# Streaming-encoder trunk: head 1's weights loaded and used for two token blocks ahead of the third token block, gate transposes one group later

### What is the reference?

```python
# w_in: (2048, 14348); x_prompt (8, 2048, 2048), x_sample (8, 64, 2048): one batch element per core
def _project(x, w_in, fox_bf):
    z = einsum('btd,dn->btn', x, w_in)
    q, k, v, f, g_fox, b_gate, c_gate, h_in, g_conv, mq, g_mem = split(z, ...)
    # q, k, v: 12 heads x 128
    logf = log_sigmoid(f + fox_bf)                       # (B, T, 12)
    ...
def _fox_prompt(q, k, v, logf):                          # per head
    cum = cumsum(logf, axis=1)
    s = q @ k.T * 128 ** -0.5 + cum[t] - cum[s]          # causal
    return softmax(s) @ v                                # later times silu(g_fox), then projected
# k, v, logf are outputs too; the conv branch, the memory branch, the merge gates,
# the output projection and the layer norm follow and are not touched
```

### Which lines change?

The load of head 1's k, q and g weights moves from behind all of x to between x1 and x2, in two halves. After block 1, three groups of head 1 are computed: k of blocks 0 and 1 and q of block 0. The gate group of head 0, block 3, moves ahead of the transposes of the forget logits. The groups k of block 2, g of block 0 and k of block 3 of head 1 stand in the later prologue; before, k of blocks 0, 1 and 2 stood there, and q and g of block 0 and k of block 3 were fill in head 0's attention.

```diff
--- before.py
+++ after.py
@@ -451,13 +451,15 @@
         load_vw(0, g, g + 1, S.dmasem(f"v0g{g}"))
         load_x(0, g, g + 1, S.dmasem(f"x0g{g}"))
         load_kw(0, g, g + 1, S.dmasem(f"k0g{g}"))
-    for tb in (1, 2):
-        for g in range(4):
-            load_x(tb, g, g + 1, S.dmasem(f"x{tb}g{g}"))
+    for g in range(4):
+        load_x(1, g, g + 1, S.dmasem(f"x1g{g}"))
+    for g in range(0, 4, 2):
+        load_kw(1, g, g + 2, S.dmasem(f"k1g{g}"))
+    for g in range(4):
+        load_x(2, g, g + 1, S.dmasem(f"x2g{g}"))
     load_x(4, 0, 4, S.dmasem("x4"))
     load_x(3, 0, 2, S.dmasem("x3a"))
     load_x(3, 2, 4, S.dmasem("x3b"))
-    load_kw(1)
     load_vw(1)
 
     pj = [0]
@@ -608,6 +610,7 @@
     load_const()
     stream_block(1)
     load_late()
+    run_all(k_group(1, 0) + k_group(1, 1) + q_group(1, 0))
     for tc in range(8, 12):
         run_all(v_group(0, tc))
     run_all(k_group(0, 2) + q_group(0, 2) + g_group(0, 2))
@@ -621,7 +624,7 @@
     S.add(DVE, TS(fl2, fl2, -1.0, ALU.mult), reads=[r_ftm], writes=[r_ftm])
     S.add(SP, DMA(O["fl_p"], ftm[:, 0:16, :]), reads=[r_ftm], dmasem=d_fl)
     S.add(SP, DMA(O["fl_s"], ftm[0:NS, 16, :]), reads=[r_ftm], dmasem=d_fl)
-    run_all(k_group(0, 3) + q_group(0, 3))
+    run_all(k_group(0, 3) + q_group(0, 3) + g_group(0, 3))
     for tc, (t0, tn) in enumerate(TCH):
         bk, o = (2 + tc // 4, (tc % 4) * 128) if tc < 16 else (6, 0)
         S.add(PE, TR(banks[bk][0:H, o:o + tn], ftm[0:tn, tc, :], identf[0:tn, 0:tn]),
@@ -636,7 +639,7 @@
                                                initial=0.0, op0=ALU.mult, op1=ALU.add)
     S.add(DVE, SCAN(cumP[:], logfT[:], NP), reads=[r_lf, r_one], writes=[r_cum])
     S.add(DVE, SCAN(cumS[:], lcT[:], PAST + NS), reads=[r_lc, r_one], writes=[r_cums])
-    run_all(g_group(0, 3) + k_group(0, 4) + q_group(0, 4) + g_group(0, 4))
+    run_all(k_group(0, 4) + q_group(0, 4) + g_group(0, 4) + k_group(1, 2))
     r_cscr = Res("cum_scr")
     r_cscs = Res("cum_scs")
     d_cscr = S.dmasem("cscr")
@@ -651,7 +654,7 @@
         else:
             S.add(SP, DMA(cqs[h % 2][:], cum_scr[h:h + 1, NP:NT].partition_broadcast(128)),
                   reads=[r_cscs], writes=[r_cqs[h % 2]], dmasem=d_cqs[h % 2])
-    run_all(k_group(1, 0))
+    run_all(g_group(1, 0))
     for tb in range(5):
         load_cq(0, tb)
     for c in range(16):
@@ -665,7 +668,7 @@
           reads=[bankr[3]], writes=[r_ncc])
     S.add(DVE, TS(ncc[0:NS, 24, :], banks[3][0:NS, 24 * H:25 * H], -1.0, ALU.mult),
           reads=[bankr[3]], writes=[r_ncc])
-    run_all(k_group(1, 1) + k_group(1, 2))
+    run_all(k_group(1, 3))
 
 
     M.free("logfT", "lcT", "cumP", "cumS")
@@ -996,11 +999,11 @@
                     vs += v_group(g, tc)
             if h > 0:
                 fill += k_group(n, 0)
-            fill += q_group(n, 0, past_block[0])
-            rest = [k_group(n, 1)] if h > 0 else []
-            rest += [g_group(n, 0, past_block[0]), q_group(n, 1, past_block[1])]
-            rest += [k_group(n, 2)] if h > 0 else []
-            rest += [g_group(n, 1, past_block[1]), k_group(n, 3), q_group(n, 4), g_group(n, 4)]
+                fill += q_group(n, 0, past_block[0])
+                rest = [k_group(n, 1), g_group(n, 0, past_block[0]), q_group(n, 1, past_block[1]), k_group(n, 2),
+                        g_group(n, 1, past_block[1]), k_group(n, 3), q_group(n, 4), g_group(n, 4)]
+            else:
+                rest = [q_group(n, 1, past_block[1]), g_group(n, 1, past_block[1]), q_group(n, 4), g_group(n, 4)]
             nv, nr = len(vs) // 4, len(rest)
             for k, grp in enumerate(rest):
                 fill += vs[4 * (nv * k // nr):4 * (nv * (k + 1) // nr)] + grp
```

### What did one profiled run look like?

The page is one execution under the profiler, slowest core; times in us unless marked ns, Lnnn a source line. Parts: engine busy times, 40 slices in busy tenths (PEclk is TensorE's granted clock), DMA queues, the critical chain, the costliest instruction groups (busy, mean ns, idle before and its releaser), DMA issues.

```text
span 3358.4 us, 54309 instructions; the slowest of 8 cores (3349.5 to 3358.4 us)
## 1 busy us (share of the span) xinstructions
PE 3270.0 (97%) x18645; PEld 1635.5 (49%) x18998; DVE 1237.8 (37%) x2053; ACT 907.2 (27%) x1572; POOL 851.3 (25%) x1040
## 2 busy tenths in 40 slices
PE   6899999999999999999999999999999999999998
PEld 3455555555544444444444444455444444444443
DVE  0477777777785222222211111111002331111465
ACT  1355555555553111111111111111113331111111
POOL 2243333333343221212200001222221113322233
PEclk9999999999999999999999999999999999999999
DMA  9454434343432121212143434865651115665643
GB/s 155 103 96 85 90 77 87 71 91 76 83 60 42 26 51 26 51 26 51 23 104 101 116 75 104 180 151 140 148 141 26 26 27 131 139 146 142 206 164 122
DMA packets 156356, 315.72 MB, mean 94 GB/s; under 512 B 32736, under 2 KB 60000, under 8 KB 151660
## 3 DMA queue, kind: packets, MB, share of 16 engines
q0 software_dynamic: 43936, 134.54, 24.1%
q1 hardware_dynamic: 112152, 177.70, 16.9%
HBM read 351.39 MB, written 95.32 MB: 133 GB/s over the span
## 4 chain that ended last, share of the span: by engine, by line
PE 93%; DMA 3%; DVE 1%; issue 1%; POOL 0%; ACT 0%; another core or an unknown queue 0%; DVEq 0%; ACTq 0%; POOLq 0%; SPq 0%
PE bank L146 93%; DMA xT<-xTp 1%; DMA fv_p<-v 1%; DVE st L181 0%; DMA wcb<-wcM 0%; DVE acc L173 0%; DVE rr L181 0%; POOL xT L155 0%; PE bank L149 0%; ACT pt L163 0%; POOL wv L155 0%; ACT sc L163 0%; POOL wkqg L155 0%; DVE pt L173 0%
## 5 line engine op out<-in xcount | busy, mean ns | idle before, releaser
L146 PE MATMUL bank<-xT,wcb 128*128 128x512 bf16 (+1 forms) x3755 | 713.3, 341 | 5.6 <-DMA wcb<-wcM 1.1
L146 PE MATMUL bank<-xT,cwb 128*128 128x512 bf16 (+1 forms) x3767 | 692.0, 341 | 4.7 <-DVE sx L169 0.7
L146 PE MATMUL bank<-xT,wkqg 128*128 128x512 bf16 (+1 forms) x2815 | 589.5, 342 | 9.3 <-DMA wkqg<-wkqg 2.5
L173 DVE TENSOR_TENSOR mt<-bank,gt 128x512 f32<-128x512 f32 (+1 forms) x240 | 143.3, 598 | 1027.1 <-PE bank L146 950.7
L146 PEld LDWEIGHTS bank<-xT,wcb 128*128 128x128 bf16 x3840 | 326.5, 98 | 361.3 <-issue 1.6
L146 PEld LDWEIGHTS bank<-xT,cwb 128*128 128x128 bf16 x3840 | 323.0, 98 | 360.3 <-issue 0.8
L163 ACT ACTIVATE pt<-st,ncc 128x512 bf16<-128x512 f32 (+4 forms) x492 | 317.0, 649 | 376.5 <-DVE st L181 306.1
L163 ACT ACTIVATE gt<-bank,bm 128x512 f32<-128x512 f32 (+1 forms) x240 | 146.9, 612 | 957.9 <-PE bank L146 954.2
L146 PEld LDWEIGHTS bank<-xT,wkqg 128*128 128x128 bf16 x2880 | 242.8, 98 | 251.7 <-issue 10.5
L181 DVE SCALAR_TENSOR_TENSOR st<-bank,cq 128x512 f32<-128x512 f32 x480 | 291.2, 607 | 147.8 <-PE bank L146 126.2
L173 DVE TENSOR_TENSOR acc<-acc,pt 128x512 f32<-128x512 f32 (+3 forms) x396 | 265.1, 669 | 0.7 <-DVE st L181 0.2
(11 more groups left out here) (148 smaller groups left out, 2564.3 us busy)
## 6 DMA issues: line engine op xcount, KB each, us to landing
m_scr<-mt SPq DMA_DIRECT2D x128, 256.0 KB, 2.0
pv<-m_scr SPq DMA_DIRECT2D x128, 256.0 KB, 4.4
cwb<-wc POOLq DMA_DIRECT2D x10, 2048.0 KB, 15.0
wkqg<-wkqg POOLq DMA_DIRECT2D x44, 384.0 KB, 8.2
mw<-wm POOLq DMA_DIRECT2D x16, 1024.0 KB, 11.9
x<-xp SPq DMA_DIRECT2D x16, 1024.0 KB, 6.9
y_p<-rr SPq DMA_DIRECT2D x16, 1024.0 KB, 4.8
wcb<-wcC POOLq DMA_DIRECT2D x16, 896.0 KB, 9.0
```

The source lines that it names most:

```text
L146: return lambda e: e.matmul(out, lhsT=lhsT, rhs=rhs, start=start, stop=stop)
L173: return lambda e: e.tensor_tensor(out=out, in0=in0, in1=in1, op=op)
```

### What were the times without the change?

| | before |
|---|---|
| time, median of 3 runs | 3359.98 us (3357.71 to 3360.62) |
| the profiled execution | 3359.92 us, span 3358.4 us on the slowest core |
| TensorE matmul busy | 3270.0 us (97% of the span) |
| TensorE weight load, VectorE, ScalarE, GpSimd busy | 1635.5, 1237.8, 907.2, 851.3 us |
| chain that ended last | PE 93%, DMA 3%, DVE 1%, issue 1% |
| idle TensorE in the first 700 us, put down to a wait for x loads | 26.6 us in 8 waits, the longest 12.1 us |

### What happened to the run time?

The kernel needs nearly the same time, 0.38% more.

The changed kernel is slower: the ratio to the kernel before is 1.0038, 95% interval 1.0024 to 1.0052. Five of the seven compared runs took 3365.8 to 3369.0 us, where the kernel before took 3356.7 to 3360.6 us in all but one, so about 8 us (0.25%) have to be explained. The other two of the seven, 3384.0 us and the profiled execution of 3386.03 us, count in the ratio too, and in them some cores of one die show a lower granted clock (in the profiled one cores 0 and 1, means of 0.987 and 0.986 beside 0.993 to 0.996); so I read core 4, which is not one of them, wherever no other core is named.

The account below looks back on a forecast made before the run. The prediction took TensorE to bound the whole kernel, and the loads its first 110 us. Terms of +1 -4.5 -2 +1 summed to about -5 us, giving 3355 us, between 3346 and 3364.

Parts of the forecast that it names:

- 2 us gained since v groups may fill at once: Start of head 0's attention: v groups may fill at once, where before the first fill waited for a tile; 2 us gained.
- 1 us lost since VectorE comes near its limit: Head 0's attention: loses three groups, 10.3 us of fill in some 70 us, VectorE already busy 17.11 of 20 us; 1 us lost.
- block 2 (1 us lost): Prologue: block 2 lands about 11.3 us later, near 80 us; three groups of head 1 fill the gap; perhaps 1 us lost.
- block 3 (4.5 us gained): Prologue: block 3 lands near 101 us instead of 89.7, so TensorE's waits after it should go; 4 to 5 us gained.
- the wait for the second half of head 1's weights: Prologue, first group of head 1: the second weight half comes late and TensorE waits; within the perhaps 1 us lost.
- The 3.64 us counted for the forget logits: Prologue, after block 3: TensorE's largest wait there, 3.64 us, should go; part of the 4 to 5 us gained.
- The strongest way to the other side: Head 0's attention turns VectorE-bound, TensorE waits for most lost fill, clock falls again before block 2: about 3368 us; slower: 0.12.

### Why was the prediction wrong?

The kernel was forecast at 3355 us, 5 us faster, and came out about 8 us slower (ratio 1.0038, 1.0024 to 1.0052), outside the range.

- **The main cause of the measured outcome** is a wait that the forecast didn't have. With k and q and g groups gone from head 0's attention, its fill (the projection groups merged between the attention tiles) is at first mostly v groups, and the ninth copy of a v group's result on VectorE needs one of two buffers, whose output write was issued only 6.6 us earlier, right behind three loads. On core 4 that write took 15.4 us to land; VectorE, which works in program order, stood for 8.8 us, and TensorE stood 8.06 us behind it; then its clock was at the lower level for a while (0.74 granted on average over 180 to 200 us, where it was 1.00). With the three loads, and two later quarters of the same weights, moved a few tiles later and nothing else changed, the write landed in 3.4 us, the wait was gone and the kernel took 3357.1 to 3361.2 us, ratio 1.0000 (0.9990 to 1.0009). From the start of attention to the convolution branch behind all heads, the cores took 824.9 us on average with the wait (six cores) and 817.0 us with the loads moved (eight cores): the wait cost 7.9 us, which is the loss. With one of the three loads moved the write took 9.5 us, the wait was 3.0 us and the kernel took 3360.3 to 3365.4 us. With the v groups spread over the whole fill of head 0 it took 3358.8 us in both runs.
- **The step that failed** is the pair of terms for head 0's attention, 2 us gained since v groups may fill at once, and 1 us lost since VectorE comes near its limit. It looked at how much fill there is and at how busy VectorE is, not at what the fill is made of and which buffers it turns over, and so it put the wait for an output buffer at nothing without a reason. The v groups that filled the start were also the packed ones. Without the wait the stretch from the start of attention to the convolution branch is 816.1 us on core 4 (136.3 to 952.4, loads moved) where it was 825.5 us before (127.4 to 952.9): 9.4 of the 10.3 us taken out of it came back, so even without the wait the pair lost 0.9 us (0.8 on the average of the eight cores, 817.0 and 826.5 us) where a gain of 1 was forecast.
- **The terms for block 2 (1 us lost) and block 3 (4.5 us gained)** were right in mechanism and too large in sum: 3.5 us gained were forecast, 1.3 us measured on core 4 (attention starts 8.97 us later with 10.3 us more work done before it). That is one core of one execution: over 16 cores of two kernels with the old prologue attention starts at 128.7 us on average (125.3 to 132.8), over 30 cores of four kernels with the new one at 136.9 us (133.9 to 141.4), a gain of about 2 us. Block 2 did land 12 us later, block 3 and the forget logits weren't waited for any more; the wait for the second half of head 1's weights inside the first group, which was foreseen, and the one for the first half cost 4.3 us together. The 3.64 us counted for the forget logits were read on core 0, the slowest before; all waits for them came to 5.5 us there, but to 2.2 to 4.0 us on the seven other cores.
- **The strongest way to the other side**, that head 0's attention turns VectorE-bound and that the clock falls a second time in front of block 2, gave 3368 us. The time was right by luck, as was the place: TensorE waited on VectorE in head 0's attention. But its cause was not VectorE's limit. With a third buffer for the v copies and the same thinned fill VectorE was busy for 19.44 of 20 us and TensorE for 19.68; VectorE's idle time, waiting for a write, was what cost. The second fall of the clock is in the trace (0.50 granted in 80 to 84 us on core 4), but the kernel before has two stretches like it on that core as well (0.51 in 68 to 72 us, 0.59 in 96 to 100 us).
- **What the change would be worth without the wait**: nothing that can be measured here. About 2 us gained in the prologue and 0.8 lost in head 0 make 1 us, and the ratio with the loads moved is 1.0000, known to 0.001 (3 us). And with a third v buffer on either side the kernel before took 3353.5 to 3357.4 us, the changed one 3355.8 to 3361.0 us in all runs but one. In the kernel before the buffer alone starts attention 3.4 us earlier, and with the waits for the forget logits gone there the change has less to gain.

On the slow write: the Trainium skill, "DMA: Bandwidth & Descriptors", section "Queues, rings and completion order", says that all queues of a core run on the same 16 DMA engines, and that the increment that tells of a DMA's end lands only after every earlier write of that DMA engine, across its queues. The trace agrees as far as it goes: the write, on another queue than the loads, landed in 3.4, 9.5 and 15.4 us on core 4 with none, two and three loads issued ahead of it. On every core read it landed behind all loads issued ahead of it (by 0.2 to 3.4 us behind the third, on six cores). In a version of the kernel before whose v groups in head 0's attention were packed as in the changed kernel, it was issued behind the first load and ahead of the two others, and on all eight cores it landed behind the first and ahead of those two. That speaks for the order rather than for sharing alone, but no run here was made to tell them apart.

Not settled: packing the v groups of head 0's attention in the kernel before, and nothing else, made no wait and yet 3359.3 to 3363.2 us, ratio 1.0009 (0.9997 to 1.0020), which is not clear of the noise.

### What carries over to other kernels?

When work is taken out of a stretch, look at what is left there: groups whose results leave through a small ring of output buffers come closer together, and the ring must cover the landing time of a write behind the loads of that place, not that of a lone write. When an in-order engine releases another, follow its own wait one step further before its busy share is blamed. Work moved from one TensorE-bound stretch to another gains only the idle time that it fills, so count what idle time is left on both sides.

### What was not expected of the hardware?

- A 256 KB write of v took 2.0 us at the least (core 4 of the changed kernel), 15.4 us behind three loads of 256 to 384 KB (as stored in bf16), and 4.6 us when it was issued 0.4 us behind the first of them and 0.2 us ahead of the second (the kernel before with its v groups packed): some tenths of a microsecond of order decided 10 us.
- A wait of 8.06 us of TensorE costs more than itself (changed kernel, core 4): in the 10 us from 190 us on, when work was flowing again, the granted clock was still 0.90 (from 180 to 190 us 0.59):

```profile
180.00:190.00 10.00, 2.51 (x6) 0.87 (x7) 3.68 (x7) 1.98 (x6) 0.00 (x0) 0.59 0.44 101
190.00:200.00 10.00, 9.74 (x55) 4.60 (x55) 8.28 (x14) 6.40 (x12) 2.50 (x4) 0.90 0.26 39
```
